# A hybrid decoder layer on eight cores: the projected values stored once per 512 tokens instead of once per 128

### What is the reference?

```python
h = rmsnorm(x, g_attn[l])
proj = jnp.einsum('bsd,de->bse', h, w_in[l]) + b_in[l]
qa, ka, va, qb, kb, vb = jnp.split(proj, splits, axis=-1)
...
oa = sliding_window_sink_gqa(qa, ka, va, sinks[l]).reshape(B, S, WIDTH_A)
ob = dilated_mixture(qb, kb, vb, rel_table).reshape(B, S, WIDTH_B)
mixed = jnp.concatenate([rmsnorm(oa, g_out_a[l]), rmsnorm(ob, g_out_b[l])], axis=-1)
x = x + jnp.einsum('bse,ed->bsd', mixed, w_o[l])
h = rmsnorm(x, g_ffn[l])
act = jax.nn.silu(h @ w_gate) * (h @ w_up)      # einsums
x = x + act @ w_down
return rmsnorm(x, g_final)
```

### What does the change do?

One `vp` tile holds a whole window, [128 partitions][5 chunks][4 tokens][130], and there are two. A value group of `tt` takes every fourth token, from `tt` on, as its stationary columns, so partition p of the tile holds tokens 4p to 4p+3, which lie beside each other in `vsc`. There is one store per window, after its last group.

```diff
-        NXS, NMM, NO, NVP, NSPS, NUS, NQB = 3, 3, 6, 3, 3, 6, 3
+        NXS, NMM, NO, NVP, NSPS, NUS, NQB = 3, 3, 6, 2, 3, 6, 3
...
-        vp = [sj("vp%d" % i, [128, 10, 65], BF16) for i in range(NVP)]
+        vp = [sj("vp%d" % i, [128, 5, 4, 130], BF16) for i in range(NVP)]
...
-        def sp_store_v(t):
-            sp.wait_ge(s_ve, 2 * t + 2)
-            sp.dma_start(out=vsc[:, t * 128:(t + 1) * 128, :].rearrange("c p d -> p c d"),
-                         in_=vp[t % NVP][:].rearrange("p (c h) d -> p c (h d)", c=5)).then_inc(d_vp[t % NVP], 16)
+        def sp_store_v(T):
+
+            sp.wait_ge(s_ve, 8 * T + 8)
+            sp.dma_start(out=vsc[:, T * 512:(T + 1) * 512, :].rearrange("c (p t) d -> p c (t d)", t=4),
+                         in_=vp[T % NVP][:].rearrange("p c t d -> p c (t d)")).then_inc(d_vp[T % NVP], 16)
...
-            elif l in (16, 18, 20):
-                sp_store_v(4 * T + (l - 16) // 2)
-            if l == 21:
-                sp_store_v(4 * T + 3)
+            elif l == 21:
+                sp_store_v(T)
...
-                    ins = pe.matmul(bank("g", g)[:, 0:n], lhsT=h[:, k, tt * 128:(tt + 1) * 128],
+                    ins = pe.matmul(bank("g", g)[:, 0:n], lhsT=h[:, k, tt:512:4],
                                     rhs=Wp[:, k, c0:c0 + n], start=(k == 0), stop=(k == 7))
...
-                if part == 0 and t >= NVP:
-                    dve.wait_ge(d_vp[t % NVP], 16 * (t // NVP))
+                if l == 14:
+                    if T == 0:
+                        dve.wait_ge(s_vpi, NVP)
+                    if T >= NVP:
+                        dve.wait_ge(d_vp[T % NVP], 16 * (T // NVP))
                 dve.wait_ge(s_mm, g + 1)
-                h0, nh = ((2, 8), (0, 2))[part]
-                dve.tensor_tensor(out=vp[t % NVP][:, h0:h0 + nh, 0:64],
...
+                c0, nc_ = ((1, 4), (0, 1))[part]
+                h0, nh = 2 * c0, 2 * nc_
+                dve.tensor_tensor(out=vp[T % NVP][:, c0:c0 + nc_, tt, :].rearrange("p c (h d) -> p c h d", h=2)[:, :, :, 0:64],
+                                  in0=bank("g", g)[:, 0:nh * 64].rearrange("p (c h d) -> p c h d", h=2, d=64),
+                                  in1=bv_t[:, h0 * 64:(h0 + nh) * 64].rearrange("p (c h d) -> p c h d", h=2, d=64),
                                   op=ALU.add).then_inc(s_ve, 1)
...
-                sp.wait_ge(d_vp[i], 16 * len(range(i, 4 * (T + 1), NVP)))
+                sp.wait_ge(d_vp[i], 16 * len(range(i, T + 1, NVP)))
```

More of the change, by code:

```diff
@@ L315, in dve_group @@
                 tt, part = divmod(l - 14, 2)
-                t = 4 * T + tt
-                if t == 0 and part == 0:
-                    dve.wait_ge(s_vpi, NVP)
-                if part == 0 and t >= NVP:
-                    dve.wait_ge(d_vp[t % NVP], 16 * (t // NVP))
-                dve.wait_ge(s_mm, g + 1)
-                h0, nh = ((2, 8), (0, 2))[part]
-                dve.tensor_tensor(out=vp[t % NVP][:, h0:h0 + nh, 0:64],
-                                  in0=bank("g", g)[:, 0:nh * 64].rearrange("p (h d) -> p h d", h=nh),
-                                  in1=bv_t[:, h0 * 64:(h0 + nh) * 64].rearrange("p (h d) -> p h d", h=nh),
+                if l == 14:
[3 more added lines that the diff above has]
+                        dve.wait_ge(d_vp[T % NVP], 16 * (T // NVP))
+                dve.wait_ge(s_mm, g + 1)
+                c0, nc_ = ((1, 4), (0, 1))[part]
[3 more added lines that the diff above has]
+                                  in1=bv_t[:, h0 * 64:(h0 + nh) * 64].rearrange("p (c h d) -> p c h d", h=2, d=64),
                                   op=ALU.add).then_inc(s_ve, 1)
@@ L874, in mixer @@
                        (s_hb, NTT), (s_rp, 6 * NT)] + [
-                           (d_vp[i], 16 * len(range(i, NTT, NVP))) for i in range(NVP)] + [
+                           (d_vp[i], 16 * len(range(i, NT, NVP))) for i in range(NVP)] + [
                            (d_ob[i], 16 * len(range(i, 13 * NT, NO))) for i in range(NO)]:
```

### What does the profiler show before the change?

How to read it: one execution, slowest core, us unless ns; L and a number is a source line. 1 busy time by engine, 2 the same in 40 slices (tenths; PEclk the granted TensorE clock), 3 DMA queues, 4 the chain that set the end, 5 groups by cost and what they waited for, 6 DMA issues and landing times.

```text
span 3756.7 us, 94996 instructions; the slowest of 8 cores (3725.5 to 3756.7 us)
## 1 busy us (share of the span) xinstructions
PE 3388.6 (90%) x29824; PEld 2386.5 (64%) x29824; DVE 2124.7 (57%) x6573; ACT 1798.3 (48%) x4298; POOL 1003.2 (27%) x1543
## 2 busy tenths in 40 slices
PE   4789988888998965279999999999999999999999
PEld 1456655656666654257767677776777767777676
DVE  1488888888888887344444344443444434444342
ACT  3478888888888886333222232322323222232221
POOL 5333332332332200033132221322223122221320
PEclk9899999999999997689999999999999999999999
DMA  7767776667766579832113131121312213122120
GB/s 223 124 153 193 176 186 170 176 185 184 194 190 185 155 189 219 195 76 80 59 48 91 47 92 47 55 84 46 92 47 68 71 47 92 47 80 59 47 69 23
DMA packets 395864, 428.45 MB, mean 114 GB/s; under 512 B 118512, under 2 KB 311280, under 8 KB 392688
## 3 DMA queue, kind: packets, MB, share of 16 engines
q1 hardware_dynamic: 389168, 402.98, 39.9%
q0 software_dynamic: 6208, 19.40, 3.1%
HBM read 301.00 MB, written 140.67 MB: 118 GB/s over the span
## 4 chain that ended last, share of the span: by engine, by line
PE 74%; DVE 8%; DMA 6%; issue 6%; ACT 3%; POOL 2%; SPq 2%; DVEq 0%; ACTq 0%; POOLq 0%
PE pg L1110 31%; PE pm L1124 16%; PE mm L236 7%; PE pm L1092 6%; PE tpf L642 4%; PE sps L631 3%; DVE ssb L695 3%; PE pv L660 2%; PE mm L241 2%; DVE PT L705 2%; ACT P L723 2%; DMA vsc<-vp 1%; DMA udil<-usb 1%; DMA vC<-vsc 1%; PE ctp L1082 1%
## 5 line engine op out<-in xcount | busy, mean ns | idle before, releaser
L723 ACT ACTIVATE P<-ssb,usb 128x256 bf16<-128x256 f32 (+1 forms) x2048 | 857.9, 491 | 260.6 <-DVE usb L695 257.4
L1110 PE MATMUL pg<-h2T,Wg 128*128 128x256 bf16 x5632 | 731.3, 273 | 1.5 <-DVE h2T L1328 1.5
L1110 PE MATMUL pg<-h2T,Wu 128*128 128x256 bf16 x5632 | 730.8, 273 | 0.0
L1192 ACT ACTIVATE sg<-pg 128x256 f32<-128x256 f32 x704 | 264.1, 380 | 835.0 <-PE pg L1110 834.2
L1355 DVE TENSOR_TENSOR actT<-pg,sg 128x256 bf16<-128x256 f32 x704 | 295.6, 423 | 629.4 <-ACT sg L1192 626.8
L695 DVE CUSTOM_DVE_ANT_0 ssb<-sps,mka 128x256 f32<-128x256 f32 (+1 forms) x1536 | 536.5, 405 | 193.4 <-PE sps L631 127.2
L1124 PE MATMUL pm<-Wd,actT 128*128 128x512 bf16 x2816 | 613.2, 379 | 0.0
L1110 PEld LDWEIGHTS pg<-h2T,Wg 128*128 128x128 bf16 x5632 | 546.5, 98 | 83.0 <-issue 1.7
L1110 PEld LDWEIGHTS pg<-h2T,Wu 128*128 128x128 bf16 x5632 | 551.4, 98 | 64.2
L1282 DVE TENSOR_TENSOR x<-pm,x 128x512 f32<-128x512 f32 x256 | 177.1, 692 | 578.9 <-PE pm L1124 462.7
L1124 PEld LDWEIGHTS pm<-Wd,actT 128*128 128x128 bf16 x2816 | 275.4, 98 | 325.3
(11 more groups left out here) (85 smaller groups left out, 3730.4 us busy)
## 6 DMA issues: line engine op xcount, KB each, us to landing
ublk<-usb SPq DMA_DIRECT2D x128, 264.0 KB, 4.5
udil<-usb SPq DMA_DIRECT2D x128, 264.0 KB, 5.7
uo<-ublk SPq DMA_DIRECT2D x64, 528.0 KB, 6.4
uo<-udil SPq DMA_DIRECT2D x64, 528.0 KB, 7.1
xt<-x SPq DMA_DIRECT2D x64, 512.0 KB, 5.8
x<-x SPq DMA_DIRECT2D x64, 512.0 KB, 4.1
y<-x SPq DMA_DIRECT2D x64, 512.0 KB, 2.9
qkt<-ob SPq DMA_DIRECT2D x208, 128.0 KB, 4.0
```

What stands on the lines that cost most here:

```text
L723: ins = act.activation(out=at["P"][J % 3][:, t, lo:256], in_=at["ssb"][(2 * J + pair) % 3][:, t % 2, lo:256], func=AF.Exp, scale=-1.0, bia ...
L1110: ins = pe.matmul(pg[n % NPG][:, w, :], lhsT=W[:, k, f * 128:(f + 1) * 128], rhs=h2T[R % 2][:, k, :], start=(k == 0), stop=(k == 7))
L1192: act.activation(out=sg[n % 2][:], in_=pg[n % NPG][:, 0, :], func=AF.Silu).then_inc(s_sg, 1)
```

### How fast was the old version?

| | |
|---|---|
| time, median of 3 | 3757.87 us (3755.22 to 3758.12) |
| time of the profiled execution | 3758.11 us |
| its span | 3756.7 us |
| busy share of PE, DVE, ACT, POOL | 90%, 57%, 48%, 27% |
| DMA: packets, of them under 512 B | 395864, 118512 |
| 115 to 180 us: PE and DVE busy, DMA share | 47.77 us, 32.44 us, 0.70 |
| 256 to 330 us: the same | 68.49 us, 60.35 us, 0.75 |
| 845 to 1220 us: the same | 336.73 us, 326.21 us, 0.71 |
| 1700 to 3756 us: the same | 2041.93 us, 869.25 us, 0.21 |

### Faster or slower?

The kernel needs nearly the same time, 0.34% less.

Over seven runs of each kernel the changed kernel took 3745.43 us in the median, the kernel before 3758.26 us. The ratio is 0.9966 with a 95% interval of 0.9956 to 0.9977, so 12.8 us or 0.34% less. A few executions in which a whole die ran at a lower clock are left out of the ratio, not of the two medians. The profiled execution took 3742.71 us, with a span of 3741.7 us.

The account below looks back on a forecast made before the run. The prediction took TensorE to lead the chain in the first 1360 us, with DVE close behind. From 3757.9 us it took off 23.4 us of waits and added 5 us given back: about 3740 us, range 3724 to 3753 us.

Parts of the forecast that it names:

- Waits of 23.4 us on TensorE, behind 24.7 us on DVE, go away: Early windows: DVE's 24.7 us waits for three vp buffers end, saving TensorE 5.7 us in projection and 17.7 in scores.
- The sum: Whole kernel: 3757.9 us before, less 23.4 us of TensorE waits, plus 5 us given back, about 3740 us.
- A store lands after 6.7 us in the median: Stores of vp tiles: each lands after 6.7 us, and a window's fourth needs the buffer of its first.
- The later windows stay as they are: Windows after the early ones: they have no such wait for a vp buffer, so no change was expected.
- About 5 us are given back: Next window's loads and transposed inputs: they come earlier than DMA engines, 70 to 77% busy, may like; 5 us lost.
- 18 forecast: Whole kernel: the net gain expected in us, from 23.4 us saved and 5 us given back.
- The strided columns cost little: Value groups: four matmuls of 128 columns take 0.39 us with contiguous or every-fourth stationary columns, so little cost.
- Fewer and longer packets bring little by themselves: Stores of vp: 1040-byte packets for 260 lighten the DMA engines, but few later-window waits end on them.
- The way to the other side: Next window's attention loads wait for one 650 KB store, 2 us late in 15 windows: 30 us lost, about 3765 us.

### Why was the prediction right in its cause and its range?

The main cause of the 12.8 us: three buffers for the projected values were too few in the first five windows, where a 128-token store lands after 10.7 us in the median (4.8 us in the later windows) and DVE had to wait for it before it could fill a buffer again, 24.7 us in all on the slowest core. With eight such buffers and nothing else changed the kernel took 0.9957 of its time before (0.9942 to 0.9971); the whole change took 0.9966 (0.9956 to 0.9977), and 0.9962 (0.9933 to 0.9992) measured on the same chip as the eight buffers. One buffer per window is another way to the same end.

Point by point:

- *Waits of 23.4 us on TensorE, behind 24.7 us on DVE, go away.* Right in its mechanism; that 23.4 is so near is luck. The sum took 17.7 us for TensorE's waits behind DVE's scores in the early windows, but one of those four, 6.0 us, lies in the attention that runs alone, and there this row grew to 16.8 us (kernel before, first 60 to 450 us, then 1351 to 1625 us):

```profile
PE sps L627 <- DVE usb L695: 11.7, 3, 7.5
...
PE sps L627 <- DVE usb L695: 6.0, 1, 6.0
```

That leaves 17.4 us of TensorE's waits, and yet the stretch from the first value addition to the last of window 4 went from 310.4 to 285.7 us on the slowest core, 24.7 us less. The size is that of DVE's own wait, and so it is on every core, within 3 us: DVE waited 24.7, 14.2, 12.0, 21.9, 6.5, 18.3, 9.6 and 19.7 us for its stores on cores 0 to 7, and the stretch was 24.3, 12.5, 11.6, 24.5, 6.7, 19.6, 7.3 and 19.4 us longer than the 286.1 us that it takes in the changed kernel in the mean.

- *A store lands after 6.7 us in the median.* True of all stores together, but they differ by stage: 10.7 us in the median up to 420 us, 4.8 us behind. It is the first that made the wait.
- *The later windows stay as they are.* Right for the pace: from window 10 on the undisturbed window is 87.4 us in the kernel before, with strided columns alone, and in the changed kernel alike (87.5 us there). But the slowest core lost 6.1 us between windows 5 and 15, in single windows of up to 90.7 us; in the mean of the slower core of each pair it was 3.5 us.
- *About 5 us are given back.* This is the term that was mis-sized: on the slowest core it was 10.9 us, 6.1 in the later windows and 4.8 between the last window and the FFN, so that, with 1.2 us gained before the first window's values, 15.0 us were left in the profile and 12.8 in the medians, for 18 forecast. Part of it is that the slowest core before and after are not the same core. By the mean of the slower core of each pair, 21.4 us were gained and 7.6 given back, 3.5 in the later windows and 4.1 in the attention that runs alone. The wait that grew is DVE's for the stores of the attention's output rows: 21.5 us from 450 to 1560 us before, 33.3 us after, on the slowest core. The prediction looked to the loads of the next window; of these TensorE's wait for the largest, kC, fell, from 29.7 to 19.3 us. With two more buffers for the output rows the ratio stayed at 0.9961 (0.9943 to 0.9979), so that wait is not shown to cost time either. The DMA engines are 0.92 to 1.00 busy from 1360 to 1500 us on all cores of both kernels. Why something is given back stays open.
- *The strided columns cost little.* Right: loads of 113 ns for 98 ns, and with them alone 0.9987 (0.9977 to 0.9997) of the time before.
- *Fewer and longer packets bring little by themselves.* Right for the total: with eight buffers and 260-byte packets, and the queue 74.9% busy instead of 63.4%, the gain was the same. By stages it was not: with the long packets and one tile per window the slower core of each pair was, in the mean, some 10 us ahead of the kernel with eight buffers after window 15, and it gave back 7 of them in the attention that runs alone.
- *The way to the other side, one late store per window that holds up the next loads.* It did not come; the store lands after 5.5 us in the median. With the same late stores in runs of 260 bytes it did: that kernel took 1.0101 (1.0073 to 1.0130) of the time before on one chip, and 0.1 to 0.4% more in one execution on another. What the longer runs are worth here is this: with them the store could be late. The Trainium skill, in *DMA: Bandwidth & Descriptors* (Specifications), puts the smallest transfer at line rate at 512 bytes and says that below it the engine reads, modifies and writes. The trace agrees as to the rate: behind the late short stores the engines moved 24 to 67 GB/s for 7 us at a busy share of 90% or more, whereas 650 KB in runs of 1040 bytes land in 5.5 us. That they read before they write is not to be seen in it.

### What carries over to other kernels?

Where an engine waits for a buffer to be stored, look at how deep the rotation is before rebuilding the layout: one constant, from three buffers to eight, did here what new columns, a new layout and a new store did together. Read the landing time of the stores by stage, not over the whole kernel (here 10.7 us early, 4.8 us later). Size such a change by the wait of the engine that waits for the buffer (here DVE's 24.7 us), not by the waits that the profile puts down to it further on (17.4 us). If stores are batched to the end of a stage, let the runs grow with the batch: here the same bytes in short runs, all at once, made other transfers land 1.5 to 4.2 times as late. And a gain of an early stage need not last to the end, so compare kernels by marks along the span (here 24.7 us at the fifth window, 15.0 us at the end) and by more than one core.

### What did the runs show of the hardware?

In each pair of cores (0 and 1, 2 and 3, and so on) one core is behind the other at the end, in the changed kernel by 19.4 to 24.8 us, and it is not always the same one (spans and granted clock, changed kernel):

```profile
core 0: 3716.7 us, clock 0.983
core 1: 3738.2 us, clock 0.979
core 2: 3741.7 us, clock 0.978
core 3: 3722.3 us, clock 0.981
core 4: 3712.6 us, clock 0.983
core 5: 3737.4 us, clock 0.977
core 6: 3738.1 us, clock 0.980
core 7: 3714.2 us, clock 0.982
```

In the kernel before, the waits of DVE for a store of vp follow this up to window 4: 24.7, 21.9, 18.3 and 19.7 us on cores 0, 3, 5 and 7, but 14.2, 12.0, 6.5 and 9.6 us on their partners. So in the first five windows the slower partners gained 21.4 us in the mean and the faster ones 10.1 us. Over the whole span it was 14.4 and 16.1 us: the slower ones did not keep their lead. *HBM Reference* of the Trainium skill (Specifications (TRN2)) says that the two cores of a pair share the bandwidth of one memory domain. No run here had a partner idle, so this is not shown as the cause.

A weight load of TensorE took 98 ns with contiguous columns and 113 ns with every fourth, and with every sixteenth 146 ns in the median (scores of the kC units, changed kernel):

```profile
L631 PEld LDWEIGHTS sps<-kC,qzC x512: 140/146/184, 468.5 to 1525.8; 128*128 128x128 bf16 x171
```
